# A two-block transformer kernel: the norm between the blocks moves into both ways of the expert branch

### Which function is being tuned?

```python
def first_block(x, ...):
    for l in range(DEPTH):                       # DEPTH = 2
        x = x + token_mixers(rmsnorm(x, mix_norm_g[l]), ...)
        h = rmsnorm(x, ffn_norm_g[l])
        x = x + (swiglu(h, ...) if l % 2 == 0 else moe_ffn(h, ...))   # 8 experts, top 2
    return rmsnorm(x, final_norm_g)

def second_block(x, c, ...):
    for l in range(DEPTH):
        shift_m, scale_m, gate_m, shift_f, scale_f, gate_f = split(silu(c) @ ada_w[l] + ada_b[l])
        h = rms_norm(x, g_pre_mix[l]) * (1.0 + scale_m) + shift_m
        proj = h @ w_in[l] + b_in[l]             # queries, keys, values, pool input
        ...                                      # windowed attention and a causal pool, w_out
        x = x + gate_m * rms_norm(mix, g_post_mix[l])
        h = rms_norm(x, g_pre_ffn[l]) * (1.0 + scale_f) + shift_f
        x = x + gate_f * rms_norm((silu(h @ w_gate[l]) * (h @ w_up[l])) @ w_down[l], g_post_ffn[l])
    return x
```

### What was edited?

`two_ways` takes a further argument, `behind`. Where it is given (ScalarE and VectorE), each way ends with its `way_end`, the wait for the other engines' `way_end` and then the steps of `behind`, so that they stand twice in the program, and the jump comes behind them. On ScalarE `behind` is the new `joined()`: squares of half 1, the split of the first query piece, features of half 0, squares of the gained half 1, features of half 1. On VectorE it is `joined()` without `normed(0)`, which now stands behind the jump. `load_attention(0)` on ScalarE now stands behind the features of half 1 instead of ahead of them. The programs of TensorE, GpSimd and SyncE have the same rows as before.

```diff
--- before.py
+++ after.py
@@ -1145,7 +1145,7 @@
             v.then_inc(m, ("lo", p), *([("mod_summed", l, c)] if k == KD - 1 else []), sem="modulation_sums")
 
 
-        def two_ways(e, sparse, dense):
+        def two_ways(e, sparse, dense, behind=None):
             start = e.state()
 
             def way(part, steps):
@@ -1159,6 +1159,10 @@
                 e.own()
                 board.part = ""
                 e.unit.sem_inc(board.sem(e.done + "_way_end"), 1)
+                if behind is not None:
+                    e.passed, e.last = dict(start["passed"]), None
+                    ways_joined(e)
+                    behind()
                 return e.pieces, [e.counts.get(z) for z in ("weights_hi", "weights_lo")]
 
             if e.idle:
@@ -1172,10 +1176,11 @@
                 e.back(start)
                 with e.unit.Else():
                     assert first == way("dense_", dense)
-            e.passed, e.last = dict(start["passed"]), None
+            if behind is None:
+                e.passed, e.last = dict(start["passed"]), None
+                ways_joined(e)
             if isinstance(e, Tensor):
                 e.held = {}
-            ways_joined(e)
 
         def ways_joined(e):
             for done in ("tensor_done", "scalar_done", "vector_done"):
@@ -1458,6 +1463,15 @@
             def square_sum(src, tt, at, name):
                 s.then_inc(act(squared[tt], src, ACT.Square, accum_out=stat[:, at:at + 1]), name)
 
+            def joined():
+                square_sum(x3[:, 1], 1, 1, ("squares", "final", 1))
+                s.split_ahead(("q2", 0, 0), 1)
+                features((0, "mix2"), None, (0,))
+                s.wait_ge(("gained", 1))
+                s.own()
+                square_sum(xn3[:, 1], 1, 3, ("squares", "modulated", 0, 0, 1))
+                features((0, "mix2"), None, (1,))
+
             def norm_and_add(where, names, then=None, stage=None):
                 for tt in range(NT):
                     for hf in range(2):
@@ -1560,14 +1574,8 @@
                                "weights_exp")
                     s.wait_ge("slots_known", ("x_split", 0), ("x_split", 1), ("mod_out", 0))
                     load_shift_and_scale(0, 0)
-                    two_ways(s, lambda: sparse_experts(l), lambda: dense_experts(l))
-            square_sum(x3[:, 1], 1, 1, ("squares", "final", 1))
-            features((0, "mix2"), None, (0,))
-            s.wait_ge(("gained", 1))
-            s.own()
-            square_sum(xn3[:, 1], 1, 3, ("squares", "modulated", 0, 0, 1))
+                    two_ways(s, lambda: sparse_experts(l), lambda: dense_experts(l), joined)
             load_attention(0)
-            features((0, "mix2"), None, (1,))
             load_gate(0, 0)
             load_shift_and_scale(0, 1)
             load_gate(0, 1)
@@ -2128,8 +2136,8 @@
                     v.own()
                     v.then_inc(tensor(scaled[:, tt], xn3[:, tt], m3[:, 1, :], ALU.mult))
                     shift(tt)
+                v.split_ahead(("q2", 0, 0), 1)
                 features((0, "mix2"), None, (1,))
-                normed(0)
 
             def normed(tt):
                 v.wait_ge(("root", "final", tt))
@@ -2308,8 +2316,8 @@
                     router_tokens(l, 1)
                     scaled_by_root(l, "ffn", (1,))
                     experts_router(l)
-                    two_ways(v, lambda: sparse_experts(l), lambda: dense_experts(l))
-            joined()
+                    two_ways(v, lambda: sparse_experts(l), lambda: dense_experts(l), joined)
+            normed(0)
             for l in range(DEPTH):
                 second_mixer(l)
                 norm_and_add(("mix2", l), (l, 0), lambda tt, hf: (("wout2", l, hf), tt), (l, 1), (l, "ffn2"))
```

### What does the profiler show before the change?

One profiled execution on the slowest core, in us unless ns is written; L12 is line 12 of the kernel. 1 busy time (PEld: TensorE's weight loads), 2 busy tenths in 40 slices (PEclk: granted clock), 3 DMA queues, 4 the chain that ended last, 5 costly groups with the idle time before them and its releaser, 6 DMA issues.

```text
span 2088.1 us, 24723 instructions
## 1 busy us (share of the span) xinstructions
PE 2021.7 (97%) x10190; PEld 1681.7 (81%) x10190; DVE 1647.7 (79%) x1586; ACT 1190.3 (57%) x1267; POOL 63.4 (3%) x93
## 2 busy tenths in 40 slices
PE   7999999999999999999999999999979999899998
PEld 6888788878887778888888888888867787787887
DVE  5778889756878778989899999999886986676454
ACT  6444354446544367777777777777745444445443
POOL 0000010000000000000000000000010000100000
PEclk9999999999999989999999999999999999999999
DMA  8444479855444558999999999999963897534551
GB/s 310 155 175 141 153 273 379 344 196 189 146 162 142 180 217 343 363 376 349 356 362 365 352 358 362 370 364 368 371 226 127 335 380 300 187 137 172 191 181 61
DMA packets 78739, 549.03 MB, mean 263 GB/s; under 512 B 9110, under 2 KB 11030, under 8 KB 12950
## 3 DMA queue, kind: packets, MB, share of 16 engines
q1 hardware_dynamic: 74160, 536.45, 68.5%
q10 hardware_dynamic: 4460, 10.93, 1.5%
HBM read 546.20 MB, written 1.15 MB: 262 GB/s over the span
## 4 chain that ended last, share of the span: by engine, by line
PE 86%; DVE 8%; ACT 2%; POOL 1%; issue 1%; DMA 1%; ACTq 0%; POOLq 0%; DVEq 0%
PE bank L444 82%; PE bank L471 2%; DVE wlo L1125 2%; POOL small L2328 1%; ACT whi L1118 1%; DVE xn L1701 1%; DVE scoresB L1713 1%; DVE gate_tanh L1697 0%; DMA raw<-in_ffn_up 0%; DMA cols<-in_cols 0%; DVE x L2077 0%; DVE xn L2087 0%; PE bank L564 0%; DVE hTlo L1625 0%; PE bank L950 0%
## 5 line engine op out<-in xcount | busy, mean ns | idle before, releaser
L1125 DVE TENSOR_TENSOR wlo<-raw,whi 128x2048 fp32r<-128x2048 f32 x459 | 1046.6, 2285 | 253.7 <-ACT whi L1118 251.6
L1118 ACT ACTIVATE whi<-raw 128x2048 fp32r<-128x2048 f32 x459 | 877.1, 1914 | 364.4 <-PE bank L444 296.7
L444 PE MATMUL bank<-whi,hThi 128*128 128x512 f32 (+1 forms) x1088 | 428.4, 394 | 17.5 <-DVE hTlo L1625 7.9
L444 PE MATMUL bank<-whi,hTlo 128*128 128x512 f32 (+1 forms) x1088 | 419.8, 386 | 0.0
L444 PE MATMUL bank<-wlo,hThi 128*128 128x512 f32 (+1 forms) x1088 | 419.6, 386 | 0.0
L444 PE MATMUL bank<-whi,slots_hi 128*128 128x512 f32 x704 | 274.4, 390 | 0.0
L444 PE MATMUL bank<-whi,slots_lo 128*128 128x512 f32 x704 | 274.3, 390 | 0.0
L444 PE MATMUL bank<-wlo,slots_hi 128*128 128x512 f32 x704 | 274.0, 389 | 0.0
L444 PEld LDWEIGHTS bank<-whi,hThi 128*128 128x128 f32 x1088 | 206.8, 190 | 69.6 <-issue 14.3
L444 PEld LDWEIGHTS bank<-whi,hTlo 128*128 128x128 f32 x1088 | 206.6, 190 | 41.4
L444 PEld LDWEIGHTS bank<-wlo,hThi 128*128 128x128 f32 x1088 | 207.0, 190 | 39.2 <-issue 1.0
(11 more groups left out here) (321 smaller groups left out, 2316.1 us busy)
## 6 DMA issues: line engine op xcount, KB each, us to landing
raw<-in_moe_up SPq DMA_DIRECT2D x176, 1024.0 KB, 7.0
raw<-in_moe_down SPq DMA_DIRECT2D x88, 1024.0 KB, 6.9
raw<-in_w_in SPq DMA_DIRECT2D x72, 1024.0 KB, 4.8
raw<-in_ada_w SPq DMA_DIRECT2D x48, 1024.0 KB, 7.2
raw<-in_second_up SPq DMA_DIRECT2D x44, 1024.0 KB, 4.9
raw<-in_ffn_up SPq DMA_DIRECT2D x22, 1024.0 KB, 5.5
raw<-in_second_down SPq DMA_DIRECT2D x22, 1024.0 KB, 4.8
raw<-in_w_out SPq DMA_DIRECT2D x16, 1024.0 KB, 4.9
```

The lines of the kernel that those rows point to most:

```text
L444: m = mm(dst, l_, r_, start=start and i == 0, stop=stop and i == len(pairs) - 1)
L1118: s.then_inc(s.unit.activation(split_slots(p)[0][:, 0:n], slot_of_ring(raw, p, NRAW)[:, 0:n], ACT.Copy), ("hi", p), sem="weights_hi")
L1125: e.then_inc(e.unit.tensor_tensor(lo[:, 0:n], slot_of_ring(raw, p, NRAW)[:, 0:n], hi[:, 0:n].bitcast(F32), ALU.subtract), ("lo", p), sem=sem)
```

### How fast was the old version?

| what | value |
|---|---|
| median of three timed executions | 2097.22 us (2089.78, 2097.22, 2097.58) |
| the execution that was profiled | 2089.93 us, of which the span is 2088.1 us |
| instructions in the span | 24723 |
| busy: TensorE / VectorE / ScalarE / GpSimd | 97% / 79% / 57% / 3% |
| TensorE clock, mean over the span | 0.992 of full speed |
| read from memory | 546.20 MB |

### What was predicted before the run?

TensorE, busy 97% of the span, was taken as the bound, so only its gaps could give time back. Late keys +2.7 and clock +1.7 gave +4.4 us on 2093.6: 2098.0 us, range 2089 to 2105.

### What happened to the run time?

The kernel needs nearly the same time, 0.35% more.

| | median us | lowest to highest | runs | to before |
|---|---|---|---|---|
| before | 2092.20 | 2089.38 to 2097.58 | 8 | |
| changed | 2101.01 | 2097.00 to 2104.14 | 8 | 1.0035 [1.0023, 1.0047] |

The account below looks back on a forecast made before the run.

Parts of the forecast that it names:

- The jump leaves the path of half 0: At the join, VectorE's scale product and shift, and then TensorE's first transposes, start 3.1 us earlier.
- the root is no longer ahead by much but in time: GpSimd's root, done at 1526.53, comes before VectorE's product ends at 1526.6, so the shift need not wait.
- The split of the first query piece moves in: Ahead of half 0's low parts: hidden on ScalarE, VectorE's delays them 1.6 us; keys and values start 1.4 us earlier.
- Half 1: TensorE's transposes of half 1 come 1.7 us earlier, bounds 0.8 and 2.7; first query product near 1541.5, without its gap.
- What is queued behind the jump: ScalarE's attention loads issue late; first bias addition 4.9 us later, keys turned 2.7 us later, TensorE idle some 6 us.
- `normed(0)` moves with the jump and is covered by the wait for the landing: VectorE's normed x behind the jump costs nothing while the load's wait covers it; uncovered, 1.28 us.
- the first rival: Attention loads land in time, so the keys are turned 2.2 us earlier than before: 2091.4 us, chance 0.04.
- The clock: TensorE's new gap ahead of the turned keys brings another half-clock stretch costing 1.7 us, bounds nothing and 3 us.
- The base: The time of the kernel before that the forecast counted from: 2093.6 us, the mean of four executions.
- two pairs: The four executions of the kernel before were read as 2089.78 and 2089.93, 2097.22 and 2097.58.
- The other rivals: Besides a late landing: ScalarE's jump stalls nothing at its new place, +0.1 to +1.8 us, 2093.7 to 2095.4, chance 0.10.
- The third rival: The 2 MB issued straight behind the attention loads make them land late: +11.4 us, 2105.0 us, chance 0.08.

Follow-up runs that it names:

- e3: The changed kernel without the early split of the first query piece on ScalarE and VectorE; 2102.62 us, 1.0036 to before.
- e1: The changed kernel with the four attention loads put back ahead of half 1's features, inside both ways; 2097.8 us, 1.0018 to before.
- e2: The kernel before with only the four attention loads moved behind half 1's features; 2103.9 us, 1.0044 to before.
- e5: e1 with the jump moved deep into the second mixer on both engines, normed x and later loads inside both ways; 2090.22 us, 0.9985 to before.
- e4: The changed kernel with 48 unused matmuls on TensorE in the gap ahead of the turned keys; 2096.9 us, 1.0014 to before.
- e9: The changed kernel with the three gate, shift and scale loads (2 MB) issued some 50 us later; 2101.6 us, 1.0038 to before.

### Why was the prediction right, and where it was off?

The forecast, 2098.0 in 2089 to 2105 with 0.92 on the same, holds: the time is 2101.0, and slower by 0.35%. The steps, in its order:

*"The jump leaves the path of half 0"*: right in kind, 2.3 us instead of 3.1 (6.32 against 8.61 behind the mark). The part that failed is "the root is no longer ahead by much but in time". GpSimd's second step, one column, took 1.14 us instead of the 0.27 that it takes at half 1:

```profile
1530.64 1.14 POOL L2370 TENSOR_SCALAR small<-small 128x1 f32<-128x1 f32 x1
...
1537.79 0.27 POOL L2370 TENSOR_SCALAR small<-small 128x1 f32<-128x1 f32 x1 [4.01 <-ACT attended L1464]
```

It ran beside VectorE's product (1530.42 to 1531.65) and ended 0.13 us after it. The shift therefore waited 0.80 us for the root, which is what is missing of the 3.1.

*"The split of the first query piece moves in"*: right. It delayed the low parts, as forecast (1.6 us; 1.5 by e3), and the query product had no wait.

*"Half 1"*: mis-sized. Its transposes came 0.64 us earlier, under the lower bound of 0.8, where I took 1.7. Of the 1.04 us that are missing, 0.70 are the late root: keys and values of half 0 start at 10.45 behind the mark, where 1532.3 is 9.75. The rest is the clock. From there to the transposes 4.54 us passed (4.43 before), where I took 4.2, as TensorE "should have its clock back earlier". It had not: it started 2.3 us earlier, but its matmuls came at full pace from 14.0 us behind the mark on, 14.5 before, and 16 of half 0's 24 ran at half clock. I took the middle of two bounds where the row of before (4.59 us) was the better guide.

*"What is queued behind the jump"*: right, step by step, and undersized: the jump of ScalarE, the loads behind it, VectorE's wait for one of them, TensorE's gap, 7.40 us for "some 6 us". The first issue is 18.90 us behind the mark, where 1540.2 is 17.65 (1.25 later, 1.04 of it from half 1), and the landing took 6.49 us, not the 5.2 of before:

```profile
DMA to landing us min/median/max: 6.5/6.7/6.8
```

Together they put the turned keys 5.08 us late, where +2.7 was forecast. e1 and e2 show it from both sides: with the loads early 4.0 us are back, and the late loads alone cost 7.2.

*"`normed(0)` moves with the jump and is covered by the wait for the landing"*: true of the changed kernel, but what it covered was more than I counted. The normed x was to be done at 1541.8, 19.25 us behind the mark; in e1, with the cover gone, it was done at 22.16. 1.2 us of that are half 1's, and the rest is VectorE's jump, which begins only behind the last low part, not beside the wait for it. The rows of before say so: the normed x followed the last low part at 1540.66; 1.7 earlier is 1539.0, and with 3.0 and 1.28 behind it 1543.2, not 1541.8. So the first rival was mispriced: with the loads in time it gave the keys 2.2 us earlier than before, and e1 turned them 1.5 us later, with a gap and a half clock besides. It also left out that ScalarE's jump holds the next split, whatever the four loads do. In e5 the loads and both jumps have left this place, and that wins 2.5 us.

*"The clock"*: right. 1.7 us was taken; 7.0 less the 5.1 of the keys leaves 1.9, and e4, which keeps the wait but not the half clock, shows the same.

Sum at the join: 5.1 + 1.9 = 7.0 against +4.4. The upper bound was 6.6, exceeded by 0.4: half 1 fell outside its bounds, and the landing, 1.3 us longer, had none in the sum. The time lies in 2089 to 2105 all the same because that range was widened to both pairs of executions of the kernel before, so the hit of the range is in part luck; the sign and the chain of the loss are not.

*The base.* The "two pairs" of executions were no pairs: 35 runs lie from 2089.4 to 2097.6. Counting from the mean of four, 2093.6, was 1.4 us above the median of the eight runs now shown.

*The other rivals.* ScalarE's jump did stall at its new place: 2.19 us of "issue" stand between its last high part and the first load on the chain, against the 2.6 us taken (1.78 in e9, 3.64 in e1). That something is brought in there, which the prediction only argued, the trace shows in the queues of the kind "instruction". Queue q14 has two packets between 1525.2 and 1528.4 before; in the changed kernel it has none between 1530.2 and 1533.0, where neither VectorE nor ScalarE jumps any more, and three between 1543.9 and 1547.2, where they do; in e5 it has none between 1529.9 and 1546.5, and four between 1575 and 1600, deep in the mixer. The page "Runtime: NRT & Kernel Launch" of the Trainium skill, section "Instruction fetch mechanics", has a fetch behind a branch whose target is not held; these packets and the stalls on VectorE (2.96 us before, 2.07 changed, 3.19 in e1) agree with it. None of the stalls fits the 51 ns of the page "Advanced Engine Details and Errata" of the Trainium skill, section "Control Flow Timing"; the measurement decides. The third rival, a late landing, was partly true (+1.3 us), but at most 0.6 us of it by its mechanism, as e9 shows. What lengthens the landing is open: the same load took 5.2 to 8.7 us over these kernels.

### What carries over to other kernels?

Before moving a jump off a path, list for each engine what stands behind it: the loads it issues are hidden before and may be the path after, and their issue has to go ahead of the jump with the rest. A stall is not removed by moving it to a place where it's covered by a wait that could itself be removed; put it where the engine really has nothing to do for longer than the stall (here deep in the mixer), and only then count its gain. Where work restarts behind an idle TensorE, part of an earlier start is lost until the clock is back: in e3 2.3 us at the transposes of half 0 became 1.6 at those of half 1.

### What was not expected of the hardware?

- A GpSimd instruction on one column took 0.27 us with VectorE idle (half 0 before) or making low parts, of whose two inputs one is a bank of TensorE (half 1 now), and 1.14 us beside VectorE's product of two tensors in memory, ending 0.13 us after it. In the kernel before the same is seen at half 1, where it took 0.78 us, ended 0.14 us after VectorE's product and is part of the wait of 0.81 us for GpSimd. The page "GPSIMD Engine Reference" of the Trainium skill, section "Specifications", says that the two engines share their interfaces to the memory, with contention when VectorE's instruction has two inputs from it; these rows agree.
- A load of 256 KB from ScalarE's queue took 5.2 us in one kernel and 8.7 us in another (e1), so a landing time from two samples is a poor bound.
- Where TensorE falls to half clock differs between executions, also where the program is the same: the three stretches ahead of the mark stand in the profile of the changed kernel and of e5, but not in those of the kernel before, e2 and e4. Why one execution has more of them than another is open.
